# Moving three loads and one gather at the entry of an expert stage: down weights of expert 2 and 4, per-layer weights, rows of expert 1

### What does this kernel compute?

```python
D_MODEL = 1024; N_EXPERTS = 16; EXPERT_FF = 512; TOP_K = 2; PLE_DIM = 256

def hier_moe(h, w_rg, b_rg, w_re, b_re, w_gate, w_up, w_down):
    ...   # top-1 group of 4, then the top-2 experts inside it
    gates = jnp.sum(jax.nn.one_hot(eid, N_EXPERTS, dtype=f32) * (gw * ew)[..., None], axis=1)
    hg = jnp.einsum('nd,edf->nef', t, w_gate)
    hu = jnp.einsum('nd,edf->nef', t, w_up)
    act = jax.nn.silu(hg) * hu * gates[..., None].astype(t.dtype)
    return jnp.einsum('nef,efd->nd', act, w_down).reshape(bsz, L, D)

def trunk(x, p, ssm_in, conv_in, hg_in, W):
    ...
        x = x + mix
        x = x + hier_moe(rmsnorm(x, W['norm_ffn_w'][i]), ...)
        gate = jax.nn.sigmoid((rmsnorm(x, W['norm_ple_w'][i]) @ W['w_ple_gate'][i]).astype(f32))
        x = x + (gate * (p[i] @ W['w_ple_proj'][i]).astype(f32)).astype(x.dtype)
```

### What does the change do?

Expert 2's down weights are issued right behind its gate weights, before the wait for the store of the token rows. Expert 4's down weights go to a fifth home, used once (the token-row staging `htok` and a part of the constants), behind the first gather; after that the four homes are dealt out anew (`down_home`, `down_free`). The per-layer weights are issued by ScalarE in turn 6, and the eight jobs run two to a turn in turns 8 to 11. Expert 1's row numbers come from a second small product, so its gather is issued next to expert 0's.

```diff
+ONCE = 4
+PLE_FROM = 8
...
-    v.add("idx")
+    for i in range(2):
+        v.add("idx", i)
...
+        once = htok[:, :, :].rearrange("p a b -> p (a b)")
+        once_end = K[:, K_AFTER + P:K_AFTER + P + D]
+        def down_home(t):
+            if t < ONCE:
+                return t, 1
+            return (t - ONCE - 1) % DOWN_SLOTS, 2 + (t - ONCE - 1) // DOWN_SLOTS
+        def down_free(t):
+            return t - ONCE if t <= ONCE + DOWN_SLOTS else t - DOWN_SLOTS + 1
+        def down_rows(t, k):
+            if t == ONCE:
+                return once[:, D * k:D * k + D] if k < 3 else once_end
+            return DN[down_home(t)[0]][:, D * k:D * k + D]
...
+            def load_once():
+                rows = ins["w_exp_down"][0, ONCE].rearrange("(c p j) d -> c p (j d)", c=2, j=2)
+                eng.dma_start(once[:, 0:2 * D], rows[0]).then_inc(main.wd_once, 16)
+                eng.dma_start(once[:, 2 * D:3 * D], rows[1, :, 0:D]).then_inc(main.wd_once, 16)
+                eng.dma_start(once_end, rows[1, :, D:2 * D]).then_inc(main.wd_once, 16)
...
             load_gate(2)
+            load_down(2)
             eng.wait_ge(hrow_out, 48)
             eng.wait_ge(main.rows[0], 16)
-            load_down(2)
-            ple_weights(ld_pp)
+            load_once()
...
             def next_down(t):
-                eng.wait_ge(main.d_full, t - DOWN_SLOTS + 1)
+                if t == ONCE:
+                    return
+                eng.wait_ge(main.d_full, down_free(t))
                 load_down(t)
...
-            eng.wait_ge(v_took, jv["idx"] + 1)
-            gather_halves(0)
+            for t in range(2):
+                eng.wait_ge(v_took, jv["idx", t] + 1)
+                gather_halves(t)
             eng.wait_ge(tab_ready, 1)
-            move_tokens(1, CHECK + 3)
+            move_tokens(2, CHECK + 3)
...
+                    if PLE_FROM <= t < PLE_FROM + PLE_JOBS // 2:
+                        ple_job(2 * (t - PLE_FROM))
                     halves_rows(t + 1)
                     if t > first:
                         halves_down(t - 1)
                     halves_act(t)
-                    if 1 <= t <= PLE_JOBS:
-                        ple_job(t - 1)
+                    if PLE_FROM <= t < PLE_FROM + PLE_JOBS // 2:
+                        ple_job(2 * (t - PLE_FROM) + 1)
...
+            def ple_weights():
+                eng.wait_ge(main.d_full, ONCE + 1)
+                eng.dma_start(pT[:, :, :].rearrange("p a b -> p (a b)"), ins["p"]).then_inc(ld_pp, 16)
+                eng.dma_start(wpp[:, :].rearrange("p a b -> p (a b)"), ins["w_ple_proj"]).then_inc(ld_pp, 16)
...
-            one_hots(1, TAB0)
-            ts(first_at[:, :], full("idx")[:, 0:1], AWAY, ALU.add, K[:, K_HALF:K_HALF + 1], ALU.add).then_inc(v_took, 1)
+            one_hots(1, 2)
+            ts(first_at[:, 0:1], full("idx", 0)[:, 0:1], AWAY, ALU.add, K[:, K_HALF:K_HALF + 1], ALU.add).then_inc(v_took, 1)
+            one_hots(2, TAB0)
+            ts(first_at[:, 1:2], full("idx", 1)[:, 0:1], AWAY, ALU.add, K[:, K_HALF:K_HALF + 1], ALU.add).then_inc(v_took, 1)
```

More of the change, by code:

```diff
@@ L132, in __init__ @@
         self.wd = [sem(f"{k}_wd{i}") for i in range(DOWN_SLOTS)]
+        self.wd_once = sem(f"{k}_wd_once")
         self.rows, self.sent = pair("rows"), pair("sent")
@@ L445, in build @@
         row_of = ctx.enter_context(nc.sbuf_tensor("rows", [P, 2, 3 * E], mybir.dt.uint32))
-        first_at = ctx.enter_context(nc.sbuf_tensor("first_at", [P, 1], mybir.dt.uint32))
+        first_at = ctx.enter_context(nc.sbuf_tensor("first_at", [P, 2], mybir.dt.uint32))
         most = ctx.enter_context(nc.sbuf_tensor("most", [P, 1], mybir.dt.int32))
@@ L568, in load_down @@
             def load_down(t):
-                load("w_exp_down", t, DN[t % DOWN_SLOTS], main.wd[t % DOWN_SLOTS])
+                s = down_home(t)[0]
+                load("w_exp_down", t, DN[s], main.wd[s])
+            def load_once():
[3 more added lines that the diff above has]
+                eng.dma_start(once_end, rows[1, :, D:2 * D]).then_inc(main.wd_once, 16)
             def ple_gate_weights(done):
@@ L573, in ple_gate_weights @@
                     eng.dma_start(WP[:, g], ins["w_ple_gate"][g]).then_inc(done, 16)
-            def ple_weights(done):
-                eng.dma_start(pT[:, :, :].rearrange("p a b -> p (a b)"), ins["p"]).then_inc(done, 16)
-                eng.dma_start(wpp[:, :].rearrange("p a b -> p (a b)"), ins["w_ple_proj"]).then_inc(done, 16)
             eng.wait_ge(v_full, jv["os", HH - 1] + 1)
@@ L791, in gather_halves @@
                     eng.wait_ge(main.x_full, t - 1)
-                at = row_of[:, 0, t:t + 1] if t else first_at[:, 0:1]
+                at = row_of[:, 0, t:t + 1] if t >= 2 else first_at[:, t:t + 1]
                 eng.indirect_dma_start(
@@ L1201, in _ @@
             halves = [slice(CAP * c, CAP * c + CAP) for c in range(2)]
[L1202 to L1209, removed]
+            for t in range(2):
+                ps = open_v("idx", t)
+                eng.wait_ge(oh_ready, t + 1)
+                for i in range(3):
+                    for c in range(3):
+                        for r in halves:
+                            last = mm(ps[r, 0:1], OH[:, t, i], places[:, i, c:c + 1], start=(i == 0 and c == 0),
+                                      stop=(i == 2 and c == 2))
+                last.then_inc(v_full, 1)
             def table(name, first, turns):
@@ L1358, in halves_down @@
             def halves_down(t):
-                p, s, turn = t % 2, t % DOWN_SLOTS, t // DOWN_SLOTS
-                wd = DN[s].rearrange("p (k c) -> p k c", k=4)
+                p = t % 2
                 eng.wait_ge(main.t_took, t + 1)
@@ L1364, in halves_down @@
                     eng.wait_ge(main.d_took, t - 1)
-                eng.wait_ge(main.wd[s], turn * 16 + 16)
+                if t == ONCE:
+                    eng.wait_ge(main.wd_once, 48)
+                else:
+                    s, loads = down_home(t)
+                    eng.wait_ge(main.wd[s], 16 * loads)
                 for k in range(4):
@@ L1370, in halves_down @@
                         last = mm(bank[6 + p][r, :], actT[:, p, k % 2, CAP * (k // 2):CAP * (k // 2) + CAP],
-                                  wd[:, k, HALF * c:HALF * (c + 1)], start=(k == 0), stop=(k == 3))
+                                  down_rows(t, k)[:, HALF * c:HALF * (c + 1)], start=(k == 0), stop=(k == 3))
                 last.then_inc(main.d_full, 1)
@@ L1733, in _ @@
                 halves_silu(t)
+                if t == ONCE + 2:
+                    ple_weights()
+                if PLE_FROM <= t < PLE_FROM + PLE_JOBS // 2:
+                    ple_take(2 * (t - PLE_FROM))
                 if t + 1 < E:
@@ L1736, in _ @@
                 halves_turned_act(t)
-                if 1 <= t <= PLE_JOBS:
-                    ple_take(t - 1)
+                if PLE_FROM <= t < PLE_FROM + PLE_JOBS // 2:
+                    ple_take(2 * (t - PLE_FROM) + 1)
             for n in range(KT):
```

### What does the profiler show before the change?

One profiled execution on the slowest core, in us unless ns is written; L12 is line 12 of the kernel. 1 busy time (PEld: TensorE's weight loads), 2 busy tenths in 40 slices (PEclk: granted clock), 3 DMA queues, 4 the chain that ended last, 5 costly groups with the idle time before them and its releaser, 6 DMA issues.

```text
span 631.9 us, 9494 instructions
## 1 busy us (share of the span) xinstructions
PE 589.1 (93%) x3745; PEld 388.3 (61%) x3745; DVE 290.3 (46%) x938; ACT 170.2 (27%) x408; POOL 62.6 (10%) x94
## 2 busy tenths in 40 slices
PE   6999999999999998999997989999988797899995
PEld 4888888886678887888775333333333232234684
DVE  3796296668499998433114611001100001025574
ACT  2224147404453326442003211111110000100333
POOL 0101022110111111100000201211121110100000
PEclk9998999999999999999999889999999997999999
DMA  9834338997117576269997689999999999996001
GB/s 354 326 145 145 119 126 314 330 350 296 68 71 252 170 277 237 82 222 382 412 422 280 232 327 426 426 420 421 425 425 426 423 424 420 428 414 285 2 0 68
DMA packets 24766, 179.66 MB, mean 284 GB/s; under 512 B 3834, under 2 KB 4234, under 8 KB 13840
## 3 DMA queue, kind: packets, MB, share of 16 engines
q1 hardware_dynamic: 14160, 147.21, 57.8%
q0 software_dynamic: 9680, 30.35, 13.4%
q10 hardware_dynamic: 880, 1.47, 0.7%
HBM read 167.55 MB, written 17.39 MB: 293 GB/s over the span
## 4 chain that ended last, share of the span: by engine, by line
PE 80%; DMA 13%; DVE 3%; ACT 2%; issue 1%; SPq 0%; DVEq 0%; POOLq 0%; ACTq 0%
PE bank L879 30%; PE bank L1332 13%; DMA arena<-in_w_exp_up 11%; PE bank L1125 9%; PE bank L1370 7%; PE bank L1463 5%; DMA arena<-h_rows,rows 1%; PE bank L1343 1%; PE bank L968 1%; PE bank L1382 1%; PE bank L1029 1%; PE bank L1083 1%; DMA arena<-in_w_in_first 1%; PE bank L978 1%; PE bank L1418 1%
## 5 line engine op out<-in xcount | busy, mean ns | idle before, releaser
L879 PE MATMUL bank<-hT,arena 128*128 128x264 f32 x768 | 176.3, 390 | 0.0
L879 PEld LDWEIGHTS bank<-hT,arena 128*128 128x128 f32 x768 | 145.8, 191 | 25.8 <-issue 1.3
L1332 PE MATMUL bank<-arena,hT 128*64 128x512 f32 x512 | 122.5, 634 | 17.6 <-DMA arena<-in_w_exp_up 12.6
L1332 PEld LDWEIGHTS bank<-arena,hT 128*64 128x64 f32 x512 | 39.9, 146 | 91.7 <-issue 90.1
L1787 DVE SCALAR_TENSOR_TENSOR hT<-hT,sq,bank 128x256 f32<-128x256 f32 x16 | 7.7, 480 | 139.1 <-ACT hT L1702 139.1
L1779 DVE TENSOR_TENSOR arena<-arena 128x256 f32<-128x256 f32 (+7 forms) x146 | 60.4, 457 | 12.7 <-ACT arena L1594 5.8
L1370 PE MATMUL bank<-arena,sq 128*64 128x512 f32 x256 | 58.5, 598 | 0.9 <-ACT sq L1707 0.9
L1125 PE MATMUL bank<-arena 128*128 128x264 f32 x256 | 58.1, 387 | 1.0 <-issue 1.0
L1125 PEld LDWEIGHTS bank<-arena 128*128 128x128 f32 x256 | 48.3, 190 | 10.1 <-issue 2.0
L1702 ACT ACTIVATE hT<-bank 128x256 f32<-128x256 f32 x16 | 6.1, 384 | 142.6 <-PE bank L1332 142.6
L1526 ACT ACTIVATE arena<-bank 128x264 f32<-128x264 f32 x40 | 15.6, 390 | 100.7 <-PE bank L879 100.6
(11 more groups left out here) (284 smaller groups left out, 604.7 us busy)
## 6 DMA issues: line engine op xcount, KB each, us to landing
arena<-in_w_exp_down SPq DMA_DIRECT2D x16, 2048.0 KB, 19.4
arena<-in_w_exp_gate SPq DMA_DIRECT2D x15, 2048.0 KB, 20.7
arena<-in_w_exp_up SPq DMA_DIRECT2D x15, 2048.0 KB, 25.4
arena<-in_w_in_rest SPq DMA_DIRECT2D x12, 2048.0 KB, 9.5
out<-arena POOLq DMA_DIRECT2D x18, 512.0 KB, 7.6
arena<-in_w_out SPq DMA_DIRECT2D x4, 2048.0 KB, 9.3
arena<-in_state_ssm POOLq DMA_DIRECT2D x8, 512.0 KB, 6.7
arena<-in_state_hgrn POOLq DMA_DIRECT2D x8, 512.0 KB, 3.8
```

What stands on the lines that cost most here:

```text
L879: last = mm(ps[:, 0:T], w[:, k], x, start=(k == 0), stop=(k == KT - 1))
L1332: last = mm(bank[p][r, :].rearrange("p (w f) -> p w f", w=2), xgT[:, p, k % 4, CAP * (k // 4):CAP * (k // 4) + CAP], gu[:, :, k, FF // 2 * ...
```

### How fast was the old version?

| what | value |
|---|---|
| time, median of 3 runs | 633.32 us (632.34 to 636.32) |
| span of the profiled execution | 631.9 us; its own time is among the three, and which one it is isn't recorded |
| PE busy (TensorE matmuls) | 589.1 us, 93% |
| DVE, ACT, POOL busy | 46%, 27%, 10% |
| granted TensorE clock, mean | 0.974 of full |
| chain that ended last | PE 80%, DMA 13%, DVE 3%, ACT 2%, issue 1% |
| lines on that chain | gate and up products 13%, DMA of up weights 11%, down products 7%, row gather 1% |
| DMA | 179.66 MB, mean 284 GB/s |

### What did the forecast say?

TensorE bounds the chain to about 469 us, then the weight stream at 424 GB/s. Saved 4.9 us, lost 3.2 and 1.5, regained about 2: some 2 us faster, 631 us, range 626 to 635.

### Faster or slower?

The kernel now needs 0.78% more time.

| kernel | median | runs | ratio to the kernel before, with its 95% interval |
|---|---|---|---|
| before | 633.34 us | 6 (632.04 to 636.32) | |
| after | 637.63 us | 6 (635.64 to 641.07) | 1.0078 (1.0049 to 1.0107) |

What follows compares the result with a forecast made beforehand.

Steps and rivals of the forecast that it cites:

- 4.9 us saved: Expert 2's down weights, 2.1 MB at 424 GB/s, issued near 338 us instead of 353.36, fill idle stream time: 4.9 us.
- the strongest way to slower: Early 2.1 MB share DMA engines with the token-row store, holding first gather and the load behind up 4 us: 636 us.
- within 1%: Outcome class for the whole kernel's time, chance 0.70; faster by over 1% had 0.22, slower by over 1% 0.08.
- 3.2 and 1.5 us lost: Between 353 us and expert 4's gate weights, positions hold 3.2 us less; near 380 us a 1.5 us hole opens.
- a cost of the eight per-layer jobs in the later turns: Jobs moved into the stretch that waits for weights; claimed to cost nothing there.
- 2 to 3 us earlier: Expert 1's gather beside expert 0's leaves the chain; expert 1 and the 376.00 us issue come 2 to 3 us earlier.
- from about 400 us the weight stream runs without a gap: Behind the TensorE chain the weight stream runs at its full 424 GB/s, so only bytes moved into earlier idle time help.

### Why was the prediction wrong?

The forecast was 631 us in a range of 626 to 635; measured were 637.63 us, a slowdown of 0.8%.

**The main cause.** The down weights of expert 2, issued about 16 us earlier, put 2.1 MB in front of the store of the normed token rows (1.08 MB), which the first gather waits for. The first packet of the store then came 3.5 us after its issue and not 0.9, and the last part, of 32 KB, took 8.36 us from issue to landing. In the kernel before, the store was through before the gather's row numbers were ready, so it cost nothing. Now the first gather was issued 18.1 us after expert 2's gate weights and not 12.7, and all that hangs on it moved: expert 0's products by 4.8 us, the next weight load by 5.5 us (353.36 to 358.85 us), expert 4's gate weights by about 3 us (376.00 to 379.01 us). Two runs show it. That load moved alone in the kernel before took 636.83 us against 633.32 (ratio 1.0047, 1.0019 to 1.0076). With it alone moved back in the changed kernel the time was 632.30 us (0.997, 0.9926 to 1.0014). The profiles of the kernel before and the changed one differ by 2.4 us (spans of 631.9 and 634.3 us) and the medians by 4.3; the rest these traces don't place, as executions of one kernel differ by up to 9 us.

**The step that failed: "4.9 us saved" by laying the load into idle time.** The prediction took the transfer time of the 2.1 MB, 4.9 us at 424 GB/s, as saved, since the DMA share was 0.38 from 347 to 357 us. The stretch is idle on average, but not free: inside it runs a short store on which everything behind depends. The 4.9 us of transfer were laid there, and the idle time only moved. In the changed kernel, expert 4's early down weights and expert 3's gate and up weights, 6.3 MB in all, are all there is to load between 358.85 us and the issue of expert 4's gate weights at 379.01 us. At 424 GB/s that is about 15 of 20 us. The store's delay had been named as the strongest way to slower, with 4 us and 636 us, but it stood at nothing in the sum, and 636 us lay outside the range; in the profile the gather moved by 5.3 us (350.15 to 355.41). The measured slowdown of 0.8% lies in "within 1%", which was given 0.70, but that is luck: the sum had the time fall by 2 us. The store's delay should have been the forecast: the row store (issued from 343.4 us) and the early load (issued near 338 us, 2.1 MB behind another 2.1 MB) overlap on the profile of before, since 4.2 MB at 424 GB/s take about 10 us.

The Trainium skill's page "DMA: Bandwidth & Descriptors" says, in "Issuing engines are not separate DMA queues" and in "Queues, rings and completion order", that loads issued by different engines run on the same 16 DMA engines, each of which takes turns between its queues, packet by packet. The trace agrees for one stretch, in the profile's own packets, which are single pieces of 4 or 8 KB: with the early load alone, the engines served 82 of weights and 82 of rows in 2.5 us, and since those of the weights were twice as large, the store had a third of the bytes. It does not agree for the first 3.5 us after the store's issue in the changed kernel, in which weights were moved and no rows; there the measurement decides. Smaller pieces were no remedy here: with the early load in 4 KB pieces, 1.08 MB of rows ran beside 1.24 MB of weights and not 1.20, and the store's last part landed 8.35 us after its issue all the same.

**The per-layer weights and the fifth home: "3.2 and 1.5 us lost".** The prediction expected two holes in the weight stream, as the per-layer weights were moved behind expert 4's gate weights and expert 4's down weights ahead of them. The holes were there in the changed kernel: the DMA share from 377 to 382 us was 0.64 and from 392 to 397 us 0.88, 1.8 and 0.6 us. But they come mostly from the early load. Without it the share was 1.00 or more from 372 to 387 us and 0.95 from 387 to 392 us, as the 2 MB then lie behind the gather; neither loss is seen in that run. From the issue of expert 4's gate weights to the end the kernels with fifth home and moved jobs took 255.3 us, those without 255.9 to 256.0 us. So this part of the change gives back about 0.7 us by these single profiles, and a cost of the eight per-layer jobs in the later turns, forecast as nothing, isn't seen.

**The second gather: "2 to 3 us earlier".** The prediction had expert 1, and with it expert 4's gate weights, come 2 to 3 us earlier, as expert 1's rows are gathered next to expert 0's. This held as a mechanism where the store was in time. With the early gather alone, expert 4's gate weights went out 35.8 us after expert 2's and not 38.5, so 2.7 us earlier: TensorE no longer waited 1.4 us for the rows of expert 1, and the products that followed took 7.09 us and not 8.78. The time was 631.99 us, too close to 633.32 to be told from it (0.9978, 0.9945 to 1.001). In the changed kernel nearly all of it was lost: expert 4's gate weights went out 41.7 us after expert 2's, and 42.0 us with the early down load alone, where expert 1's row numbers come from the table. With the store late, those numbers are ready anyway when the first gather goes out, and expert 1's gather follows 1.5 us behind it without any help. Expert 1's rows were there in time, but TensorE had stood 4.3 us for the rows of expert 0, its granted clock was 0.52 from 357 to 362 us, and expert 0's products took 8.69 us where they had taken 7.09. The slow products moved from expert 1 to expert 0, which is why expert 1 came 11.2 us behind expert 0 in the changed kernel too, and not 9.6 as with the early gather alone.

**What sets the end.** The reading that from about 400 us the weight stream runs without a gap held (423 GB/s at a share of 1.01 from 400 to 470 us), and what was drawn from it, that what comes before counts, fits the profiles to 0.8 us. TensorE comes to wait for that stream earlier with the per-layer jobs moved to later turns: the chain enters it at 426.23 us in the changed kernel and at 423.59 us without the early load, against 469.53 us before and 473.51 us with the early load alone, and that moves the end by no more than the 0.7 us above. The mistake was to count idle microseconds of the stream there; what counts is the one instant at which the stream can start to run without a gap. It hangs on a chain of store, gather and two experts' products, and not on bytes: in the profiles of all six kernels the rest took 255.3 to 256.0 us from the issue of expert 4's gate weights.

### What carries over to other kernels?

Before a bulk load is moved into a stretch in which the DMA engines look idle, look for the small transfers inside it that the next stage waits for, and work out whether the moved bytes are through before those are issued; 2.1 MB laid ahead of a 1.1 MB store cost more here than they saved. When a later stage is bound by a stream without gaps, find the event that starts that stream, and measure a change by how far it moves that event. A wait taken away can come back elsewhere with its slow clock: check that the products behind the new wait still take what they took.

### What did the runs show of the hardware?

A store issued behind 4.2 MB of loads on another queue, of which 2.1 MB were the early down weights, had its first packet 3.5 us after the issue, and 0.9 us with 2.1 MB ahead. Its last part, of 32 KB, landed after 8.36 us.

Splitting the early load into half as large pieces raised the share of the store in its first 2.5 us (0.31 of 0.98 MB, then 0.39 of 0.98 MB), but not over its whole length (1.08 MB beside 1.20 and 1.24 MB of weights), and its last part landed after 8.35 us against 8.36.

A wait of 1.4 us by TensorE at the gather was followed by a group of products at 8.78 us in place of 7.09, a wait of 4.3 us by one at 8.69. With the early down load alone, the wait was 4.5 us, the granted clock was 0.50 from 357 to 362 us and 0.63 from 362 to 367, and the group took 9.39 us. The Trainium skill's page "TensorE: Matmul & The Clock Gate" gives the two levels, in "What's actually happening", as 1.2 and 2.4 GHz; the trace agrees with 0.50 and 1.00 of full clock, and with values between them where a stretch holds both.
